# A fused decoder block: stick-breaking attention stepped over blocks of key tiles, its logits in plain fp32, and the halo logits in column groups

### Which function is being tuned?

```python
def stick_breaking_mixer(q, k, v):            # 8 heads of 64, 1024 keys
    def block(args):
        qb, t0 = args                         # 128 queries
        z = jnp.einsum('bhqd,bhkd->bhqk', qb, kh).astype(jnp.float32) * SB_DH ** -0.5
        t = t0 + jnp.arange(Q_BLOCK)
        mask = pos[None, :] < t[:, None]
        log_1mb = jnp.where(mask, jax.nn.log_sigmoid(-z), 0.0)
        later = lax.cumsum(log_1mb, axis=3, reverse=True) - log_1mb
        w = jnp.where(mask, jnp.exp(jax.nn.log_sigmoid(z) + later), 0.0)
        return jnp.einsum('bhqk,bhkd->bhqd', w.astype(vh.dtype), vh)
```

### What was edited?

Keys are taken in five blocks per head pair: tile 0, three blocks of two tiles, tile 7, so 32 steps become 20. The two tiles of a block are interleaved: one holds the even and one the odd positions of 256 keys, so the triangular and full masks act on the sum of the two tiles' softplus, and each block has one pair of products per mask; the other tile's own term is subtracted by VectorE. For this the value projection reads its stationary operand with a stride of two columns, and so do the logits. The keys and queries are kept in plain fp32 (no high and low halves), each head's logits are one plain fp32 matmul with 64 rows of contraction, the two heads on rows 0 to 63 and 64 to 127, into banks 4 and 5. The negative mask is added by VectorE instead of a product. GpSimd adds the two tiles' softplus; the high half of the weights moves from GpSimd to ScalarE. The last block of a head pair has no product with the full mask. The halo's differential logits become 16 plain fp32 matmuls of 32 output rows each, head u in rows 32u to 32u + 31, so that its softmax runs on 128 partitions; its transposes become products with a matrix that also adds the two maps.

```diff
+def key_rows(j):
+    if j in (0, NT - 1):
+        return slice(P * j, P * (j + 1))
+    first = P + 2 * P * ((j - 1) // 2) + (j - 1) % 2
+    return slice(first, first + 2 * P - 1, 2)
+SB_BLOCKS = ((0,), (1, 2), (3, 4), (5, 6), (7,))
     for u in range(1, 4):
         run(parts_of(("K", (SB, u, 0)), ("Q", (SB, u)), ("K", (SB, u, 1))),
-            [(at, ("sb", NT * (u - 1) + j)) for j, at in enumerate((2, 5, 8, 10, 16, 18, 20, 22) if u == 1 else (2, 4, 6, 9, 15, 18, 20, 22))])
-    run(parts_of(*[("V", (DA, 0, i)) for i in range(NT)]),
-        [(7 + 4 * j, ("sb", NT * 3 + j)) for j in range(NT + SB_TAIL)])
+            [(at, ("sb", NB * (u - 1) + b)) for b, at in enumerate((2, 6, 11, 17, 21))])
+    run(parts_of(*[("V", (DA, 0, i)) for i in range(NT)]), [(at, ("sb", NB * 3 + b)) for b, at in enumerate((5, 14, 23, 31, 39, 46, 52, 57, 60, 62))])
...
 # GpSimd
-                    if 0 <= i < HEADS * NT:
-                        copy(w_hl[:, i % NW, 0], zc[:, i % NZ]).then_inc(s["w_hi"], 1)
+                        total = e[:, k % NE, tiles_in(k) - 1]
+                        if tiles_in(k) == 2:
+                            pool.tensor_tensor(total, total, e[:, k % NE, 0], ALU.add).then_inc(s["both_ok"], 1)
...
 # ScalarE
                         act.wait_ge(s["fin_o"], 1)
-                        at_least(act, s["z_ok"], NT * (u - 1))
+                        at_least(act, s["z_ok"], NB * (u - 1))
+                        act.activation(k_sb[:, u % 2, cols], ps_g, ACT.Copy).then_inc(s["values_out"], 1)
...
-                    act.activation(zc[:, k % NZ], bank(4 + k % 2)[:, 0:2 * NQ], ACT.Copy).then_inc(s["zc_ok"], 1)
+                    out = of_tiles(zc[:, k % NZ], k).rearrange("p t (h q) -> p t h q", h=2)
+                    act.activation(out, logits(k), ACT.Copy).then_inc(s["zc_act"], 1)
...
+                    act.activation(of_tiles(w_hl[:, i % NW, 0], i), w, ACT.Copy).then_inc(s["w_hi"], 1)
...
 # VectorE
+                    if k % NB < MASKED:
+                        dve.tensor_tensor(z.rearrange("p t (h q) -> p t h q", h=2), logits(k), mask, ALU.add).then_inc(s["zc_dve"], 1)
+                    dve.tensor_scalar(e_k, z, EXP_CAP, None, ALU.min).then_inc(s["cap_ok"], 1)
+                i = k - TRI + 1
+                if 0 <= i < SB_STEPS and tiles_in(i) == 2:
+                    dve.wait_ge(s["both_ok"], paired(i))
+                    dve.tensor_tensor(zc[:, i % NZ], zc[:, i % NZ], e[:, i % NE], ALU.subtract).then_inc(s["near_ok"], 1)
+                    later = bank(6)[:, 0:2 * NQ].rearrange("p (o n) -> p o n", o=1).to_broadcast([P, tiles_in(i), 2 * NQ])
+                    dve.tensor_tensor(z_i, z_i, later, ALU.subtract).then_inc(s["sarg_ok"], 1)
...
 # TensorE
-                    rows = slice(P * i, P * (i + 1))
+                    rows = key_rows(i) if b == SB else slice(P * i, P * (i + 1))
                     mm = product(pe, ps_g[:, 0:2 * P], hT[:, part, 0, rows], hT[:, part, 1, rows], w_hi, w_lo, first, last)
...
-                    mm = product(pe, z, k_u[:, 0, tile], k_u[:, 1, tile], q_bd[:, u % 2, 0], q_bd[:, u % 2, 1], True, j > 1)
-                    if j < 2:
-                        mm = pe.matmul(z, masks[:, 0], negmask[:, j], start=False, stop=True, skip_group_check=True)
+                    else:
+                        logits_wait(pe, k - 1)
+                    for n, j in enumerate(SB_BLOCKS[b]):
+                        for h in range(2):
+                            rows = slice(DH * h, DH * (h + 1))
+                            mm = pe.matmul(bank(4 + h)[:, NQ * n:NQ * (n + 1)], k_sb[rows, u % 2, key_rows(j)], q_sb[rows, u % 2],
+                                           start=True, stop=True, skip_group_check=True)
...
-                if 0 <= i < K:
+                if 0 <= i < SB_STEPS and i % NB < NB - 1:
                     pe.wait_ge(s["sarg_ok"], i + 1)
                     for part in range(2):
+                        mm = pe.matmul(later, masks[:, 1 if i % NB == 0 else 3], sp_hl[:, i % NS, part], start=False, stop=False,
+                                       skip_group_check=True)
...
+                    for n, j in enumerate(SB_BLOCKS[b]):
+                        mm = product(pe, bank(7)[:, 0:2 * NQ], v[:, j, 0, cols], v[:, j, 1, cols], w_hl[:, i % NW, 0, n],
+                                     w_hl[:, i % NW, 1, n], j == 0, j == NT - 1)
...
-                        for u in range(HEADS):
-                            mm = product(pe, T0[:, cols], hq[:, u, 0], hq[:, u, 1], keys(u)[:, 0, cols], keys(u)[:, 1, cols],
-                                         u == 0, u == HEADS - 1)
+                        for part in range(2):
+                            for u in range(HEADS):
+                                rows = slice(HALO_ROWS * u, HALO_ROWS * (u + 1))
+                                mm = pe.matmul(T0[rows, cols], hq[:, u], f32(keys(u)[:, part, cols]), start=part == 0, stop=part == 1,
+                                               skip_group_check=True)
...
-                        mm = pe.transpose(bank(7)[:, 16 * i:16 * (i + 1)], lgh[:, P * i:P * (i + 1)], ident[0:16, 0:16])
+                        mm = pe.matmul(bank(7)[:, 8 * i:8 * (i + 1)], lgh[:, P * i:P * (i + 1)], pick, start=True, stop=True,
+                                       skip_group_check=True)
```

More of the change, by code:

```diff
@@ L34 @@
 HALO = 2
+HALO_ROWS = 32
 NQ = P + HALO
@@ L226, in is_plain, with tiles_in, paired @@
 def is_plain(g):
-    return GROUPS[g][0] == "V" and GROUPS[g][1][0] != SB
+    kind, args = GROUPS[g][:2]
+    return (kind == "V" and args[0] != SB) or (kind == "K" and args[0] == SB)
 HI_GROUPS = [g for g, group in enumerate(GROUPS) if group[0] in "VK" and not is_plain(g)]
+def key_rows(j):
[3 more added lines that the diff above has]
+    return slice(first, first + 2 * P - 1, 2)
+def tiles_in(k):
+    return len(SB_BLOCKS[k % NB])
+def paired(k):
+    return sum(tiles_in(n) == 2 for n in range(k + 1))
 def make_order():
@@ L376 @@
 LO_LAG = 8
+SB_BLOCKS = ((0,), (1, 2), (3, 4), (5, 6), (7,))
+NB = len(SB_BLOCKS)
+SB_STEPS = HEADS * NB
+MASKED = 2
 TRI, REST, W_EXP, W_LO, PV = 2, 3, 3, 4, 5
-SB_TAIL = PV
 SIG_TILES = ((0, 2 * KT), (2 * KT, 3 * KT))
@@ L499, in program @@
         half_mx = small[:, 49:53].rearrange("p (h i) -> p h i", h=2)
-        hmx, hnm, hsm, hrs, hsgn = (small[0:16, 41 + i:42 + i] for i in range(5))
+        hmx, hnm, hsm, hrs, hsgn = (small[:, 41 + i:42 + i] for i in range(5))
         tmp = sb(stay, "tmp", [P, 4, NQ])
@@ L537, in program @@
             hg_o = by_head(hge[:, 0:HEADS * NQ])
-        q_bd = sb(region_b, "sb_q", [P, 2, 2, 2 * NQ], F32R)
+        q_sb = sb(region_b, "sb_q", [P, 2, NQ])
         masks = sb(region_b, "sb_masks", [P, 5, P], F32R)
-        negmask = sb(region_b, "sb_negmask", [P, 2, 2 * NQ], F32R)
-        k01 = sb(region_b, "k01", [P, 2, 2, S], F32R)
[L542 to L548, removed]
+        negmask = sb(region_b, "sb_negmask", [P, 3, NQ])
+        with ExitStack() as scratch:
+            k_sb = sb(scratch, "k_sb", [P, 2, S])
+            zc = sb(scratch, "sb_zc", [P, NZ, 2, 2 * NQ])
+            e = sb(scratch, "sb_e", [P, NE, 2, 2 * NQ])
+            sp_hl = sb(scratch, "sb_sp", [P, NS, 2, 2 * NQ], F32R)
+            w_hl = sb(scratch, "sb_w", [P, NW, 2, 2, 2 * NQ], F32R)
+        with ExitStack() as scratch:
+            sb(scratch, "below_masks", [P, 2 * S])
+            mask_raw = sb(scratch, "sb_mask_raw", [P, 5, P])
+        k01 = sb(region_b, "k01", [P, 2, 2, S], F32R)
         k23 = sb(region_b, "k23", [P, 2, 2, S], F32R)
@@ L612, in ring, with last_use, of_tiles, logits @@
             return W[:, i % SLOTS, part] if i < LATE else W_late[:, (i - LATE) % LATE_SLOTS, part]
+        def last_use(eng, k):
+            if k % NB < NB - 1:
+                eng.wait_ge(s["rest_ok"], sum(n % NB < NB - 1 for n in range(k + 1)))
+            else:
+                eng.wait_ge(s["tri_ok"], k + 1)
+        def of_tiles(ap, k):
+            return ap[:, 0:tiles_in(k)]
+        def logits(k):
+            n = tiles_in(k)
+            return T0.rearrange("p (h n) -> p h n", h=2)[:, :, 0:n * NQ].rearrange("p h (t q) -> p t h q", t=n)
+        def logits_wait(eng, k):
+            masked = k % NB < MASKED
+            count = sum((n % NB < MASKED) == masked for n in range(k + 1))
+            eng.wait_ge(s["zc_dve" if masked else "zc_act"], count)
         def raw_of(n):
@@ L803, in _ @@
                     pool.wait_ge(s["fin_o"], 1)
[L804 to L807, removed]
+                    pool.wait_ge(s["sb_const_in"], 32)
+                    copy(masks[:], mask_raw[:]).then_inc(s["mask_ok"], 1)
                 elif kind == "sb":
                     k = args[0]
-                    i = k - W_EXP
-                    if 0 <= i < HEADS * NT:
-                        pool.wait_ge(s["w_ok"], i + 1)
-                        at_least(pool, s["pv_ok"], i - NW + 1)
```

(149 more changed lines are left out.)

85 lines of the change are left out of this document (38 added, 47 removed).

### What does the profiler show before the change?

One profiled execution on the slowest core, in us unless ns is written; L12 is line 12 of the kernel. 1 busy time (PEld: TensorE's weight loads), 2 busy tenths in 40 slices (PEclk: granted clock), 3 DMA queues, 4 the chain that ended last, 5 costly groups with the idle time before them and its releaser, 6 DMA issues.

```text
span 628.2 us, 10896 instructions; the slowest of 8 cores (624.1 to 628.2 us)
## 1 busy us (share of the span) xinstructions
PE 600.8 (96%) x4318; PEld 552.7 (88%) x4318; DVE 278.3 (44%) x574; ACT 231.3 (37%) x507; POOL 191.7 (31%) x186
## 2 busy tenths in 40 slices
PE   4789999999999999999999999999999999999996
PEld 4789897889999888989999888988899999999995
DVE  3866304445483167777600011155442225444544
ACT  3643223444222155665611111121523134544445
POOL 0000082222040578667640400121100211445542
PEclk9999999999999999999999999999999999999999
DMA  8862237001010131021011321898779999999000
GB/s 256 224 249 68 69 103 232 34 34 34 1 67 2 73 135 34 34 67 35 2 34 34 101 101 67 213 339 236 202 232 328 326 319 345 342 316 344 29 1 35
DMA packets 25730, 89.49 MB, mean 142 GB/s; under 512 B 2968, under 2 KB 3992, under 8 KB 25680
## 3 DMA queue, kind: packets, MB, share of 16 engines
q1 hardware_dynamic: 25680, 88.80, 44.4%
HBM read 88.24 MB, written 0.54 MB: 141 GB/s over the span
## 4 chain that ended last, share of the span: by engine, by line
PE 81%; DVE 9%; DMA 3%; ACT 3%; issue 2%; SPq 0%; ACTq 0%; DVEq 0%
PE ps L1483 26%; PE ps L431 15%; PE ps L433 15%; PE ps L432 15%; DMA conv<-in_conv 2%; PE ps L1588 1%; PE ps L1742 1%; DMA raw<-in_weights 1%; PE ps L1598 1%; PE ps L1663 1%; DVE xr L1392 1%; PE ps L1763 1%; PE ps L1492 1%; DVE xr L1367 1%; DVE sb_w L1321 1%
## 5 line engine op out<-in xcount | busy, mean ns | idle before, releaser
L431 PE MATMUL ps<-W,hT 128*128 128x256 f32 x368 | 106.5, 289 | 4.2 <-ACT v_plain L867 3.7
L433 PE MATMUL ps<-W,hT 128*128 128x256 f32 x368 | 103.8, 282 | 0.0
L432 PE MATMUL ps<-W,hT 128*128 128x256 f32 x368 | 103.6, 282 | 0.0
L766 POOL TENSOR_SCALAR W<-raw 128x1024 fp32r<-128x1024 f32 x20 | 21.2, 1061 | 188.3 <-PE ps L433 188.3
L431 PE MATMUL ps<-hT,W 128*128 128x512 f32 x192 | 77.0, 401 | 0.0
L433 PE MATMUL ps<-hT,W 128*128 128x512 f32 x192 | 76.1, 396 | 0.0
L432 PE MATMUL ps<-hT,W 128*128 128x512 f32 x192 | 76.0, 396 | 0.0
L431 PEld LDWEIGHTS ps<-W,hT 128*128 128x128 f32 x368 | 69.5, 189 | 6.0 <-ACT v_plain L867 4.2
L432 PEld LDWEIGHTS ps<-W,hT 128*128 128x128 f32 x368 | 69.4, 189 | 0.4 <-issue 0.2
L433 PEld LDWEIGHTS ps<-W,hT 128*128 128x128 f32 x368 | 69.0, 188 | 0.0
L1483 PEld LDWEIGHTS ps<-h_own,raw 128*128 128x128 f32 x480 | 56.2, 190 | 2.7 <-issue 2.3
(11 more groups left out here) (270 smaller groups left out, 1211.4 us busy)
## 6 DMA issues: line engine op xcount, KB each, us to landing
raw<-in_weights SPq DMA_DIRECT2D x82, 512.0 KB, 8.0
raw_w<-in_weights SPq DMA_DIRECT2D x35, 512.0 KB, 13.7
raw_k<-in_weights SPq DMA_DIRECT2D x23, 512.0 KB, 15.4
xr<-in_x SPq DMA_DIRECT2D x8, 512.0 KB, 10.5
raw_a<-in_weights SPq DMA_DIRECT2D x8, 512.0 KB, 16.7
da_bias<-bias_rows SPq DMA_DIRECT2D x4, 448.0 KB, 9.6
raw_v<-in_weights SPq DMA_DIRECT2D x2, 512.0 KB, 16.4
sb_mask_raw<-in_sb_masks SPq DMA_DIRECT2D x1, 580.0 KB, 5.9
```

What stands on the lines that cost most here:

```text
L431: eng.matmul(out, a_hi, b_hi, start=start, stop=False, skip_group_check=True)
L432: eng.matmul(out, a_hi, b_lo, start=False, stop=False, skip_group_check=True)
L433: return eng.matmul(out, a_lo, b_hi, start=False, stop=stop, skip_group_check=True)
L766: return pool.tensor_scalar(out_ap, in_ap, 1.0, 0.0, ALU.mult, ALU.add)
```

### How long did it take before?

| | |
|---|---|
| median of 3 runs | 630.68 us |
| profiled execution, its own time / span of its slowest core (core 5) | 629.95 / 628.2 us |
| spans of the 8 cores | 624.1 to 628.2 us |
| granted TensorE clock of the cores | 0.995 to 0.998 |
| TensorE matmul busy | 600.8 us (96%), 4318 records |
| VectorE / ScalarE / GpSimd busy | 278.3 / 231.3 / 191.7 us |
| chain that ended last | TensorE 81%, VectorE 9%, DMA 3%, ScalarE 3%, issue 2% |
| stick-breaking stage, first to last start of its matmuls | 219.6 to 319.7 us |
| VectorE maximum at line 1325, 260 columns | 531 ns, x32 |
| VectorE subtract at line 1147, 512 columns | 692 ns, x6 in this stage |
| ScalarE Exp at line 982, 260 columns | 422 ns, x32 |
| ScalarE copy out of PSUM at line 880, 512 columns | 596 ns, x6 in this stage |

### What happened to the run time?

New time over old: 0.9878, so faster.

The changed kernel takes 622.98 us (median of 4 runs, 621.81 to 624.39), against 630.68 us for the kernel before in the same series: a ratio of 0.9878, 95% interval 0.9845 to 0.9912, so 7.7 us faster, give or take 2. Some executions of every kernel are slower, with the cores of a die at a lower granted clock (one of the kernel before took 706.71 us here), and the times and ratios of this document leave them out. The profiled execution took 621.99 us, its slowest core spans 619.9 us, and the median span of the eight cores fell from 625.3 to 618.6 us.

A forecast was written before the change was run, and what follows sets the result against it. The prediction took TensorE as the bound in the stick-breaking stage. Savings on mask products, logits and halo logits, together about 14 us, less 4 us charged for TensorE stalls, gave about 620.5 us, range 614.5 to 627.5 us.

The forecast's parts named there:

- TensorE is the bound, so the time follows its list: Stick-breaking stage: TensorE busy 24.99 of 25 and 20.00 of 20 us, so time follows TensorE work removed, less new stalls.
- Mask products, 56 x 118 ns, 6.6 us less: Stick-breaking mask products: 128 records become 72, saving 56 at 118 ns each, 6.6 us less.
- Logits, 7.8 us for the 128 half-array records, 4.5 us less: Stick-breaking logits: 12.3 us before; 128 new records, 15.6 us in a row, overlap between heads to 7.8, saving 4.5.
- Halo logits, 3 us less: Halo's differential logits: 24 x 227 ns, 5.4 us, become 32 records in four column groups, taken as 2.5 us.
- 4 us for TensorE stalls: Stick-breaking stage: fuller VectorE work, longer step chains and GpSimd's weight splits were charged 4 us of TensorE stalls.
- Strided stationary reads may load slower: The 288 value matmuls with strided stationary reads might load slower, also ending at about 634 us; no separate chance given.

### Why the prediction came out right, and where its steps were not

The main cause of the gain is that 56 of 128 mask products left TensorE's list: issued again into spare columns, with nothing else changed, they made the kernel 5.5 us slower (ratio 0.9965 in place of 0.9878) and its stick-breaking stretch 6.4 us longer, back to 184.9 us from 178.5, against 185.1 us before the change. The whole change measured 7.7 us less (622.98 against 630.68 us); the other parts nearly cancel: logits 3 us more, waits 3 us less, the halo 0.8 us less.

- "TensorE is the bound, so the time follows its list": held. It idles 0.1 us in the 100 us of the stage, and what the returned mask products (6.5 us) and 11 more stays in the half array (4.3 us) hold of TensorE is what the stretch grew by (6.4 and 4.3 us).
- "Mask products, 56 x 118 ns, 6.6 us less": held; issued again, they made the stretch 6.4 us longer.
- "Logits, 7.8 us for the 128 half-array records, 4.5 us less": failed. The two heads do run side by side: one tile more costs 0.25 us in half arrays and 0.49 us over all rows (0.67 less 0.42, and 0.85 less 0.36 us). But each stay in the half array costs 0.36 us besides, 0.09 on the way in, 0.17 in it and 0.10 on the way out, and there are 20 stays. 20 x 0.36 + 32 x 0.25 is 15.2 us (15.6 measured, a wait of 0.1 to 0.6 us included), 3 us more than the 12.4 us of before, not 4.5 less. Two runs show it. Splitting 11 blocks so that the mask products stand between their tiles added 4.0 us, with the same matmuls. Giving up the half arrays at an unchanged count of matmuls left the time as it was (622.29 us, ratio 0.9860), where the prediction's 7.8 us against 128 records at 0.1115 us one after another asked for 6.5 us more. The kernel before already had the row: its 48 differential logits run in eight stays of six, and by their starts each lost the same 0.09 and 0.10 us on the way in and out, so they held TensorE for 7.1 us inside the stays and 8.7 us with the borders, which the busy time of 7.7 us does not tell. The Trainium skill, "TensorEngine Tiling (Array Packing)", Key Properties, says that changing the tiling mode drains TensorE; the 0.09 and 0.10 us agree.
- "Halo logits, 3 us less": too high by half. The step put 227 ns on a 512-column record, the pace of fp32r; a record of a plain fp32 product takes nearly twice that (0.43 us from one set of four to the next), so eight sets take 3.6 us, 3.8 with entry and exit, against 5.6: 1.8 us less. The products that replaced the transposes gave about 1 us back (1.8 us against 0.8), which the sum had left out.
- "4 us for TensorE stalls": failed, with the sign wrong. Beyond their pace, TensorE's starts in the stretch show about 3.2 us of waits before (0.9, 0.6 and 0.4 us the longest, a mask product's and two value products' behind VectorE) and 0.1 to 0.6 us after, by core. VectorE's own work in the stage went from 69.5 to 63.5 us in 100 us, so 15.9 us in 25, where the prediction had estimated 17 to 18 us in some 20: the operations are wider, but 20 steps have fewer of them, and the low halves of the keys are gone. That the worry had ground is shown by doing one VectorE operation of each step twice, which cost 5.0 us; the two cores of it that kept their full clock in that stage lost 3.5 to 3.9 us to waits.
- "Strided stationary reads may load slower": they do, but it cost next to nothing. The loads of the 288 value matmuls with a stride of two take 198 ns (median) where the same loads took 188 before, hidden beneath the matmuls: the median distance between these matmuls' starts is 119 ns before and 120 after, and all 384 of the value projection grew by under 0.2 us in sum. The Trainium skill, "SBUF — State Buffer", in the note on 16-byte cachelines under "Door 1: The DMA port swizzle", lets fp32 keep full bandwidth while two accesses fall in one line, as with every second element here. The trace agrees for the matmuls' pace and not quite for the loads, which are 5% longer.

So in the stick-breaking stretch -6.6 (masks) + 3.1 (logits) - 3 (waits) gives -6.5 us, where 6.6 were measured. The forecast of 620.5 us was near by luck: a logits term too good by about 7.5 us met a stall term too dark by about 7. Of the 2.5 us that are left to the measured 623.0, the halo is 2.2 (3 us forecast, 0.8 measured: 1.8 less the 1 us of the new products). Why the waits shrank was not isolated by a run: fewer and further spaced steps, and the key halves that VectorE no longer writes, both changed; the account of the waits is argued, that of the masks and of the logits is shown.

### What carries over to other kernels?

Price packed small matmuls by the stay, not by the matmul: find an existing stay of the same shape in the trace and read the start before it and the start behind it, then gather the packed work in as few stays as its buffers allow. Take the pace of a matmul from a group of the same type and width, since a plain fp32 record and an fp32r record of equal columns differ nearly twofold (0.43 and 0.23 us at 512). When TensorE shows no idle time, a product that is dropped is worth its full pace, but test the margin of the next engine with one doubled operation before you move more work onto it.

### What did the runs show of the hardware?

- Two 64-row plain fp32 matmuls of different halves start 7 ns apart; the first and the last round of a stay hold TensorE for 0.21 to 0.22 us, those between them 0.11 us. The change between array shapes cost 0.09 us in and 0.10 us out, for 64-row fp32r, 64-row fp32 and 32-column fp32 alike.
- Four 32-column plain fp32 matmuls of 512 columns start within 20 ns of each other, the sets 0.43 us apart.
- A 2.14 us gap of TensorE in one run was followed by 2.4 us at a granted clock of 0.50, the 1.2 GHz level, in which a 512-column fp32r product took 0.43 us from start to start in place of 0.23. On core 2 of the same run the fourth step waited 1.98 us, and the clock in the 2.4 us behind it was 1.00; on core 1 it waited 1.71 us, and the pace behind it was the lower one. So the length of the gap alone did not decide it.
- Stationary operands read with a stride of two elements load in 198 ns in place of 188 (128 x 128 fp32r); the pace of 256-column matmuls stays at 119 to 120 ns, and plain fp32 records of 130 columns over all rows start 0.117 us apart in place of 0.111.
